# New start addresses for the matmul operands in SBUF of a streaming encoder kernel

### What is the reference?

```python
for layer in range(DEPTH):                      # DEPTH = 2
    xn = rmsnorm(h, norm_mix_g[layer])
    mix = s5_mlstm_mixer(xn, ...) if layer % 2 == 0 else swa_sink_attention(xn, ...)
    h = h + mix
    h = h + conv_gated_mlp(rmsnorm(h, norm_ffn_g[layer]), ffn_w_up[layer], ..., ffn_w_down[layer])
return rmsnorm(h, norm_final_g)

def conv_gated_mlp(xn, w_up, conv_w, conv_b, w_down):      # 1024 -> 2 x 2816 -> 1024
    gate, val = jnp.split(xn @ w_up, 2, axis=-1)
    return (silu(causal_dwconv(gate, conv_w, conv_b)) * val) @ w_down
```

### Which lines change?

The running address is moved up to a given distance past a multiple of 2048 at three places, and inside one plan of buffers at a fourth. `raw` stays where it was, `whi` and `wlo` begin at a multiple of 2048, `xhi`, `xlo` and `base` (`ahi`, `alo`, `qT`, `kT`, `aq`) 1024 past one, `ohi` and `olo` 512 past one. No instruction, shape, wait or order is changed.

```diff
+LINE, W_PHASE, X_PHASE, A_PHASE, O_PHASE = 2048, 0, 1024, 1024, 512
...
+    def start_at(phase):
+        top[0] += (phase - top[0]) % LINE
+
     raw = sb("raw", [P, RAWS, 8 * P])
+    start_at(W_PHASE)
     whi = sb("whi", [P, RING, 8 * P], f32r)
     wlo = sb("wlo", [P, RING, 8 * P], f32r)
+    start_at(X_PHASE)
     xn_at = top[0]
     xhi = sb("xhi", [P, KB, SEQ], f32r)
...
+    start_at(A_PHASE)
     base = top[0]
...
         for name, shape, dt in items:
+            if name == "ohi":
+                o += (O_PHASE - o) % LINE
             out.append(at(name, shape, o, dt))
```

### Where does the old version spend its time?

The page is one execution under the profiler, slowest core; times in us unless marked ns, Lnnn a source line. Parts: engine busy times, 40 slices in busy tenths (PEclk is TensorE's granted clock), DMA queues, the critical chain, the costliest instruction groups (busy, mean ns, idle before and its releaser), DMA issues.

```text
span 1074.1 us, 15530 instructions
## 1 busy us (share of the span) xinstructions
PE 1063.6 (99%) x5552; PEld 864.7 (80%) x5552; DVE 633.0 (59%) x876; ACT 464.8 (43%) x733; POOL 187.2 (17%) x245
## 2 busy tenths in 40 slices
PE   9999999999999999999999999999999999999997
PEld 8787778888888888888888777888888888888886
DVE  6798755566666666533335774756666666643332
ACT  6456664554443434332223665554343444422221
POOL 8999911200000000000000221310000000000000
PEclk9999999999999999999999999999999999999999
DMA  6551035232232222223233111323222223233322
GB/s 230 167 123 45 21 94 187 73 123 98 98 98 98 98 98 98 95 88 111 99 111 133 60 60 41 118 98 98 97 98 92 94 91 97 96 100 99 115 79 79
DMA packets 36459, 107.27 MB, mean 100 GB/s; under 512 B 7808, under 2 KB 10112, under 8 KB 36160
## 3 DMA queue, kind: packets, MB, share of 16 engines
q1 hardware_dynamic: 36416, 106.69, 30.4%
HBM read 102.09 MB, written 3.15 MB: 98 GB/s over the span
## 4 chain that ended last, share of the span: by engine, by line
PE 95%; DVE 2%; ACT 1%; DMA 1%; SPq 1%; issue 1%; POOL 0%; DVEq 0%; ACTq 0%
PE bank L1587 30%; PE bank L1589 29%; PE bank L1588 29%; PE bank L1611 2%; PE bank L1977 1%; PE bank L1954 1%; DMA raw<-wstream 1%; PE bank L1734 1%; PE bank L1799 1%; DVE ssum L1081 0%; PE bank L1698 0%; SPq L351 0%; PE bank L1678 0%; DVE wlo L1048 0%; PE bank L1762 0%
## 5 line engine op out<-in xcount | busy, mean ns | idle before, releaser
L1587 PE MATMUL bank<-xhi,whi 128*128 128x512 f32 x960 | 376.2, 392 | 0.5 <-DVE wlo L1048 0.5
L1589 PE MATMUL bank<-xhi,wlo 128*128 128x512 f32 x960 | 373.7, 389 | 0.0
L1588 PE MATMUL bank<-xlo,whi 128*128 128x512 f32 x960 | 373.6, 389 | 0.0
L1048 DVE TENSOR_TENSOR wlo<-raw,whi 128x1024 fp32r<-128x1024 f32 x177 | 226.5, 1280 | 210.7 <-ACT whi L693 210.1
L693 ACT ACTIVATE whi<-raw 128x1024 fp32r<-128x1024 f32 x177 | 187.0, 1057 | 329.6 <-PE bank L1589 305.6
L1587 PEld LDWEIGHTS bank<-xhi,whi 128*128 128x128 f32 x960 | 180.2, 188 | 40.2 <-DVE wlo L1048 1.0
L1589 PEld LDWEIGHTS bank<-xhi,wlo 128*128 128x128 f32 x960 | 180.2, 188 | 37.6
L1588 PEld LDWEIGHTS bank<-xlo,whi 128*128 128x128 f32 x960 | 180.3, 188 | 37.2 <-issue 0.2
L1587 PE MATMUL bank<-ahi,whi 128*128 128x512 f32 (+1 forms) x374 | 142.4, 381 | 0.0
L1588 PE MATMUL bank<-alo,whi 128*128 128x512 f32 (+1 forms) x374 | 142.2, 380 | 0.0
L1589 PE MATMUL bank<-ahi,wlo 128*128 128x512 f32 (+1 forms) x374 | 142.2, 380 | 0.0
(11 more groups left out here) (264 smaller groups left out, 1052.3 us busy)
## 6 DMA issues: line engine op xcount, KB each, us to landing
raw<-wstream SPq DMA_DIRECT2D x177, 512.0 KB, 3.3
xin<-xT SPq DMA_DIRECT2D x8, 256.0 KB, 5.7
raw<-wstream SPq DMA_DIRECT2D x8, 256.0 KB, 5.1
h<-xT SPq DMA_DIRECT2D x1, 2048.0 KB, 8.6
u_scratch<-uperm SPq DMA_DIRECT2D x1, 1024.0 KB, 5.7
uc<-u_scratch SPq DMA_DIRECT2D x8, 128.0 KB, 4.9
bandsb<-band SPq DMA_DIRECT2D x1, 1024.0 KB, 4.8
outT<-outb SPq DMA_DIRECT2D x2, 512.0 KB, 2.9
```

Of the source, the lines that this page charges most:

```text
L1048: V.tensor_tensor(wlo[:, t % RING, :], raw[:, t % RAWS, :], whi[:, t % RING, :].bitcast(f32), ALU.subtract).then_inc(lo_done, 1)
L1587: MM(dst, wh, rhi, start=start, stop=False)
L1588: MM(dst, wh, rlo, start=False, stop=False)
L1589: return MM(dst, wl, rhi, start=False, stop=stop)
```

### How fast was the old version?

| | |
|---|---|
| time, median of 3 (lowest to highest) | 1076.02 us (1075.68 to 1076.44) |
| span of the profiled execution | 1074.1 us |
| TensorE matmul (PE) busy | 1063.6 us, 99%, 5552 instructions |
| TensorE weight load (PEld) busy | 864.7 us, 80% |
| VectorE (DVE), ScalarE (ACT), GpSimd (POOL) busy | 633.0, 464.8, 187.2 us |
| DMA traffic | 107.27 MB, mean 100 GB/s |

### What was expected?

TensorE was taken to bound the kernel, with 95% of the chain; 19.2 us from the input and 13.2 us from the feed-forward matmuls made 32.4 us, from 1076.0 to 1043.6 us. Predicted 1043 us, 8 times in 10 between 1013 and 1071 us.

### Did it help?

The kernel now needs 0.63% less time.

The changed kernel takes 1069.45 us (1069.38 to 1069.67, 4 runs) against 1076.01 us before (1075.68 to 1076.44, 4 runs). The ratio is 0.9937, with a 95% interval from 0.9923 to 0.9951: faster by 6.6 us.

A forecast was written before the change was run, and what follows sets the result against it.

The forecast's parts named there:

- The direction: Whole kernel: faster by over 0.2% with a chance of 0.8, within 0.2% 0.11, slower 0.09.
- the reason that the forecast gave: TensorE's matmuls: the addresses operands are read from set the spacing of starts, and the coarser start is faster by 6.7 ns.
- the gain of 32 us: Input and feed-forward matmuls: 19.2 us and 13.2 us, together 32.4 us, all on the chain.
- The step that failed: Input and feed-forward matmuls of 512 columns: extending the trend one step, to 220 ns for both operands.
- the largest term of the sum: Input products: 3 x 960 matmuls lose 6.7 ns each, 19.2 us.
- The other reading: Weights-to-operand distance counts in steps of 512: input products stay, feed-forward ones gain 6.7 ns each, 6.6 us, 1069 us.
- The strongest way to be slower: Input products: a distance of 1024 from the weights costs 2880 x 6.7 = 19 us, for 1095 us; slower overall 0.09.

### Why was the prediction wrong?

The bound was right: TensorE's matmuls, one after the other, are 95% of the chain before and after, and nearly the whole outcome lies in the time from one start to the next. The direction was right too, but not for the reason that the forecast gave: moving the down products' operands to a rounder start gains nothing by itself, and the kernel became faster because the same change also moved the weights, to a multiple of 256 bytes from the operands. As far as the forecast's reason goes, the direction was luck. The time was wrong: 1043 us was forecast, with a range from 1013 to 1071 us that just holds 1069.45 us (1076.01 before), but the gain of 32 us was five times too large.

The main cause of what was measured is the distance between the start of the weight buffers and the start of the operand that streams past them. The change makes it a multiple of 256 bytes for the down products, where it had been -64, and their matmuls of 512 columns start every 226.7 ns and no longer every 233.3 ns. 990 matmuls x 6.7 ns = 6.6 us, against a measured gain of 6.6 us; the smaller terms all but cancel: 0.3, 0.2 and 0.3 us gained in the attention's output products, in the mLSTM's queries and keys and behind the last matmul, and 0.9 us lost in the last block of the output.

- The step that failed: from 226.7 ns at 128 bytes past a multiple of 2048 and 233.3 ns at 64 past one, the prediction read a trend in the operand's own start, extended it to 220 ns, and gave the input products 19.2 us and the down products 13.2 us. The trend was one of two points, and the same two points had a second reading: the weights also began 128 past a multiple of 2048, so the input operand lay at a distance of 0 from them and the feed-forward operand at -64. Runs on the chip decided it. With the feed-forward operands alone moved to the new start, the down products stayed at 233.3 ns and the kernel took 1076.89 us against 1076.26. With the weights alone moved by 64 bytes, input and down products both went to 233.3 ns and the kernel took 1094.62 us. With weights and operands all 64 past a multiple of 2048, both were at 226.7 ns and the kernel took 1070.02 us.
- The input products, 2880 matmuls and the largest term of the sum, were therefore worth nothing. Their distance was 0 before and is 1024 after, both multiples of 256, and the trace shows 226.7 ns in both.
- The other reading stood in the prediction with its sum: if the distance counts, in steps of 512, the input stays, the down products gain 6.7 ns each, and the time is 1069 us. That was the right case, with the period too large: a distance of 256 measured 226.7 ns too. It should have been the forecast, since it explained the same two values without asking for a spacing that no row of the trace had.
- The strongest way to be slower, that a distance of 1024 costs the input products 6.7 ns each, did not come: 1024 is as good as 0, 226.7 ns. The trace of the kernel before spoke against it: the eight blocks of a weight tile lie 512 bytes apart, so that the input products there already met distances of 0, 512, 1024 and 1536 past a multiple of 2048 in one stretch, and every one of their starts came 226 or 227 ns after the last.
- A part that the prediction did not look at: the 132 matmuls of 256 columns that make the last block of the output went from 113.3 to 120.0 ns, 0.9 us back. The attention's output products gained some 0.3 us, and the 24 matmuls of the mLSTM's queries and keys 0.2 us.

What stays open is why the best spacing is 226.7 ns, which at 2.4 GHz, the clock granted in these stretches (1.00 of full speed), is 544 clock periods for 512 columns, and why one distance can give two spacings: at 64 the input products ran at 228.9 and at 233.3 ns in one execution. No distance that was run, four rests by 256 in steps of 64, gave less. Whether steps finer than 64 bytes, other buffers or fewer weight loads would change it was not tried. Whether and how the weight load and the stream get in each other's way is not shown either, only that the time depends on the distance of their starts. That a distance of 256 is as good as 0, and that 64 has two values, rests on one execution of one kernel.

### What carries over to other kernels?

Where TensorE loads new weights for every matmul and is the bound, look at the distance from start to start, not at the durations, and compare stretches that differ in nothing but the operand. If one is slower by a few per cent, count the start address of the moving operand and that of the weights from each other before counting either from a round number, and try a distance that is a multiple of 256 bytes; for this kernel's operands of rounded float32 (fp32r in the rows) this was worth 6.7 ns of 233 per matmul of 512 columns, while the matmuls of 256 columns lost as much. Look also at which distances the trace at hand already covers: here the blocks of a weight tile, 512 bytes apart, all at 226.7 ns, showed that a step of 512 costs the input products nothing. Before extending a trend of two points, list what else differs between them.

### What did the runs show of the hardware that was not expected?

- The address of the weights and that of the streamed operand act together. Moving the weight buffers by 64 bytes, and no operand, cost 25.2 us of 1069.45 (2.4%). The Trainium skill, in TensorE: Matmul & The Clock Gate, section Step-by-step: what each phase is for, has TensorE read its two operands through two independent read ports. These runs show that the spacing depends on the two start addresses together, whatever the ports; by what part of the chip is not shown.
- The same page of the Trainium skill, section Back-to-back issue gap, puts matmuls of 512 columns at 512/2.4 + 2.5 = 215.8 ns from start to start when each is taken by itself, and says that with weight loads between them both operations set the spacing, for which it gives some 131 ns at 512 columns. The traces here, with a weight load for each matmul and rounded float32 operands, show 226.7 ns at best, so that neither figure can be carried over to this kernel.
- What is best for 512 columns is worst for 256: at a distance of -64 they start every 113.3 ns and at 1024 every 120.0 ns, where the matmuls of 512 columns have 233.3 and 226.7 ns. The other distances lie between, and here too one distance gave two values: with the weights alone moved by 64 bytes, a distance of 960, it was 117.8 ns for the first 90 and 113.6 ns for the last 42 of them.
- At one and the same distance the spacing can settle at two values. With a distance of 64 the first layer's up products ran at 233.3 ns from their second tile on and the second layer's at 228.9 ns, in one execution, from the same buffers and the same sequence of matmuls.
